# A two-layer decoder trunk: extra TensorE products of constants at eight places of a kernel

### Which function is being tuned?

```python
def reference(x, ...):
    for i in range(2):
        g_mix, w_in, b_f, mix_gain, w_out = mix_params[i]
        x = x + hybrid_mixer(rmsnorm(x, g_mix), w_in, b_f, mix_gain, w_out, cos, sin)
        h = rmsnorm(x, ffn_norms[i])
        x = x + (swiglu(h, *ffn_params[i]) if i % 2 == 0 else moe_swiglu(h, *ffn_params[i]))
    return rmsnorm(x, final_norm)

def hybrid_mixer(h, w_in, b_f, mix_gain, w_out, cos, sin):
    proj = h @ w_in                       # q, k, v of 16 heads and forget logits
    ...                                   # three causal mixers: 5, 5 and 6 heads
    ya, yb, yc = rmsnorm(o_a), rmsnorm(o_b), rmsnorm(o_c)      # with mix_gain
    return concatenate([ya, yb, yc], axis=-1) @ w_out

def moe_swiglu(h, w_router, we1, we3, we2):
    logits = x @ w_router
    top_val, top_idx = lax.top_k(logits, 2)
    gates = softmax(top_val)
    ...                                   # y += gate * ((silu(xb @ we1[e]) * (xb @ we3[e])) @ we2[e])
```

### What does the change do?

A helper that multiplies constants, called at eight places.

`keep_clock(count)` issues `count` float32 products of the identity with 512 columns of the constants, into bank 0, which nobody reads afterwards. It waits for nothing and signals nothing. `const` is float32, `WIDE` is 512.

```diff
--- before.py
+++ after.py
@@ -1123,6 +1123,11 @@
                         if t == TT - 1 and k % 2 == 1:
                             ins.then_inc(tr_done, 1)
 
+            def keep_clock(count):
+
+                for _ in range(count):
+                    pe.matmul(bank[0][:, :], ident, const[:, 0:WIDE], start=True, stop=True)
+
             def await_hT(stage):
                 pe.wait_ge(hT_done, 4 * stage + 4)
 
@@ -1159,7 +1164,10 @@
 
             def mixer(layer):
                 n0 = MIX0[layer]
+                if layer:
+                    keep_clock(3)
                 transpose_tokens(3 * layer, h_ready, 8 * layer, 2)
+                keep_clock(1)
 
                 def forget():
 
@@ -1276,6 +1284,7 @@
                             transpose_probs(i)
                         else:
                             values(i)
+                keep_clock(6)
                 transpose_tokens(3 * layer + 1, y_ready, 2 * layer, 1)
                 for c in range(D // WIDE):
                     for half in range(2):
@@ -1414,6 +1427,8 @@
                 return pe.value_load(counts[0:1, NE:NE + 1], min_val=0, max_val=S)
 
             def experts(pass_no):
+                if not pass_no:
+                    keep_clock(1)
                 pe.wait_ge(pick_ready, 2 * TT * pass_no + TT)
                 gather(0)
```

### Where does the old version spend its time?

One profiled execution on the slowest core, in us unless ns is written; L12 is line 12 of the kernel. 1 busy time (PEld: TensorE's weight loads), 2 busy tenths in 40 slices (PEclk: granted clock), 3 DMA queues, 4 the chain that ended last, 5 costly groups with the idle time before them and its releaser, 6 DMA issues.

```text
span 1618.7 us, 21282 instructions
## 1 busy us (share of the span) xinstructions
PE 1546.3 (96%) x7128; PEld 1200.1 (74%) x7128; DVE 1256.6 (78%) x1557; ACT 1020.5 (63%) x1237; POOL 18.7 (1%) x47
## 2 busy tenths in 40 slices
PE   5997999999899779999999999999999999999996
PEld 4776788888677657777777777777777777777774
DVE  5665754454566579989989989989989989988996
ACT  4453444444245337777777777777777777777774
POOL 0010000000001000000000000000000000000000
PEclk9997999999799779999999999999999999999998
DMA  9331555555332238989999989988988999998991
GB/s 368 110 127 65 193 185 182 182 182 182 117 130 105 70 113 314 369 333 348 361 351 348 369 334 350 372 333 342 379 336 340 378 351 336 361 359 344 358 367 74
DMA packets 61547, 437.69 MB, mean 270 GB/s; under 512 B 7220, under 2 KB 7220, under 8 KB 8884
## 3 DMA queue, kind: packets, MB, share of 16 engines
q1 hardware_dynamic: 60484, 433.31, 71.4%
q0 software_dynamic: 1008, 3.67, 0.6%
HBM read 435.91 MB, written 1.05 MB: 270 GB/s over the span
## 4 chain that ended last, share of the span: by engine, by line
PE 89%; DVE 7%; issue 2%; ACT 1%; DMA 1%; DVEq 0%; SPq 0%; ACTq 0%
PE bank L1136 27%; PE bank L1138 26%; PE bank L1137 26%; PE bank L1373 2%; DVE w_lo L351 2%; PE bank L1299 1%; PE bank L1384 1%; DVE hid L817 1%; ACT w_hi L346 1%; PE bank L1220 1%; PE bank L1233 1%; PE bank L1219 1%; DMA const<-in_const 1%; PE bank L1251 1%; PE bank L1250 0%
## 5 line engine op out<-in xcount | busy, mean ns | idle before, releaser
L351 DVE TENSOR_TENSOR w_lo<-raw,w_hi 128x1024 fp32r<-128x1024 f32 x820 | 986.7, 1223 | 226.1 <-ACT w_hi L346 211.7
L346 ACT CAST w_hi<-raw 128x1024 fp32r<-128x1024 f32 x820 | 854.7, 1051 | 417.8 <-PE bank L1138 417.5
L1136 PE MATMUL bank<-w_hi,hT_hi 128*112 128x512 f32 (+1 forms) x1376 | 553.8, 403 | 6.2 <-DVE hT_lo L741 2.9
L1138 PE MATMUL bank<-w_hi,hT_lo 128*112 128x512 f32 (+1 forms) x1376 | 544.7, 396 | 0.0
L1137 PE MATMUL bank<-w_lo,hT_hi 128*112 128x512 f32 (+1 forms) x1376 | 543.9, 395 | 0.0
L1136 PEld LDWEIGHTS bank<-w_hi,hT_hi 128*112 128x112 f32 (+1 forms) x1376 | 248.5, 181 | 79.8 <-issue 4.9
L1138 PEld LDWEIGHTS bank<-w_hi,hT_lo 128*112 128x112 f32 (+1 forms) x1376 | 248.0, 180 | 72.5
L1137 PEld LDWEIGHTS bank<-w_lo,hT_hi 128*112 128x112 f32 (+1 forms) x1376 | 248.6, 181 | 67.7
L1136 PE MATMUL bank<-w_hi,hidT_hi 128*112 128x512 f32 (+1 forms) x560 | 222.6, 398 | 4.2 <-DVE hidT_lo L948 4.2
L1138 PE MATMUL bank<-w_hi,hidT_lo 128*112 128x512 f32 (+1 forms) x560 | 221.4, 395 | 0.0
L1137 PE MATMUL bank<-w_lo,hidT_hi 128*112 128x512 f32 (+1 forms) x560 | 221.0, 395 | 0.0
(11 more groups left out here) (179 smaller groups left out, 740.9 us busy)
## 6 DMA issues: line engine op xcount, KB each, us to landing
raw<-in_l_experts SPq DMA_DIRECT2D x336, 1024.0 KB, 4.8
raw<-in_l_ffn SPq DMA_DIRECT2D x42, 1024.0 KB, 4.9
raw<-in_l_mix SPq DMA_DIRECT2D x32, 1024.0 KB, 4.9
const<-in_const SPq DMA_DIRECT2D x1, 1168.5 KB, 9.1
x_res<-in_x SPq DMA_DIRECT2D x1, 1024.0 KB, 4.9
gain<-in_l_norm_mix POOLq DMA_DIRECT2D x2, 512.0 KB, 6.5
gain<-in_l_mix_gain POOLq DMA_DIRECT2D x2, 512.0 KB, 6.0
gain<-in_l_norm_ffn POOLq DMA_DIRECT2D x2, 512.0 KB, 3.8
```

Of the source, the lines that this page charges most:

```text
L346: act.copy(w_hi[:, m % CUT_SLOTS, :], raw_half(m)).then_inc(hi_done, 1)
L351: dve.tensor_tensor(w_lo[:, m % CUT_SLOTS, :], raw_half(m), w_hi[:, m % CUT_SLOTS, :].bitcast(F32), ALU.subtract).then_inc(cut_done, 1)
L1136: pe.matmul(out, a_hi, hi, start=first, stop=False)
L1138: return pe.matmul(out, a_lo, hi, start=False, stop=last)
```

### How fast was the old version?

| | |
|---|---|
| time, median of 3 runs | 1619.97 us (1618.86 to 1621.32) |
| profiled execution | 1620.46 us, span 1618.7 us |
| PE busy | 1546.3 us (96% of the span) |
| PEld / DVE / ACT busy | 74% / 78% / 63% |
| mean granted TensorE clock | 0.974 |
| chain that ended last | PE 89%, DVE 7%, issue 2% |

### What was expected?

The prediction took TensorE, busy for 96% of the span, as the bound. Its terms, 1.9 + 0.8 + 1.3 = 4.0 us with every clock up, were counted at about 2.8, giving 1617.2 us, 8 times in 10 between 1614.6 and 1620.0.

### What happened to the run time?

The edit hardly moved the run time (-0.26%).

The kernel takes 1616.87 us, median of 14 runs (1612.61 to 1619.33), where the kernel before takes 1620.38 us in 14 runs (1618.86 to 1623.46). The ratio is 0.9974, with a 95% interval of 0.9965 to 0.9982: 4.2 us less, between 2.9 and 5.7. The profiled execution took 1616.81 us, its span is 1615.0 us, and its mean granted clock 0.986 instead of 0.974. Ratios are of fast runs: two of the kernel before's runs beside the experiments, of 3100 and 3934 us, were slow and are left out.

What follows compares the result with a forecast made beforehand.

Steps and rivals of the forecast that it cites:

- The price of a product: Each added float32 product counts as two records: 0.47 us at full clock, 0.85 at half, from steps between 512-column products.
- Start of layer 1: Before layer 1's mixer: eight half-clock products speed up, second transposes release ScalarE 0.2 us sooner; 1.9 us in all.
- The risk: At layer 1's start, waits of about 1.5 us remain on both sides of the first transposes.
- Mixer outputs: End of each mixer: six products fit the 5.95 us wait; about 0.4 us per layer, 0.8 in all.
- Router: Between layer 1's mixer and the experts: VectorE sets the pace; mask counts 0.6 and gather 0.7, 1.3 us together.
- The mask's counts: In the router stage: the mask counts may gain 0.6 us.
- The gather of the first expert's tokens: In the router stage: 5.73 us would become 3.9, but VectorE's memsets and a cut follow, so 0.7 is counted.
- Start of layer 0: Behind layer 0's first transposes, one added product: the prediction's sum has no term for it.
- The sum: Whole kernel: 1.9 + 0.8 + 1.3 = 4.0 us if every clock holds, counted at about 2.8 us.
- The way to slower: Half-clock products overrun their waits, some 0.7 us at each of a few places: about 1622 us, chance of slower 0.06.

### Why was the prediction right, and where it was off?

The kernel became 4.2 us faster by the ratio (2.9 to 5.7), 3.5 us by the medians: 1616.87 us, where the prediction said 1617.2 in a range of 1614.6 to 1620.0. The direction came out, and the size nearly: 2.8 us were forecast. The prediction gave 0.54 to the same time and 0.40 to a faster one without a border between the two; the measured gain is 0.26% and clear of zero. Several of its terms were off, though, and part of the agreement is luck, as the points below say.

The main cause is the granted clock: constants multiplied in a wait leave TensorE at full clock for the work behind it. With the same 24 products at the same places but 8 columns wide, the ratio was 1.0 (0.9991 to 1.0009) and the mean clock 0.973 to 0.975, as before; with 512 columns it was 0.983 to 0.988 in all 14 runs. By the medians the largest part lies at the start of layer 1: with the products there alone the kernel was 2.6 us faster (1.1 to 4.1), and in the profile the stretch between its feed-forward and its forget products fell from 15.31 to 13.49 us. The intervals overlap those of the mixer outputs alone (2.4 us faster to 0.3 slower) and the router alone (2.4 faster to 0.5 slower). The Trainium skill, in "TensorE: Matmul & The Clock Gate", section "HAM oscillation — how this bites in real kernels", describes the like for a kernel whose TensorE waits for DMA: the wait brings it back to half rate, and the burst behind it starts cold. The traces agree for waits on VectorE: behind waits of 2.83 and 1.55 us eight products of 512 columns went at steps of 0.43 us instead of 0.23.

Point by point:

- **The price of a product, 0.47 us at full clock and 0.85 at half: half of what it is.** The prediction took the steps of the weights' float32r products, 0.23 and 0.43 us, for the two records of a product of constants. The constants are multiplied as float32, and their records of 512 columns follow each other at 0.43 us at full clock (six in 2.57 us, where the next instruction came right behind them) and 0.85 us at half, so that a product takes 0.86 and 1.7 us. Three of them ahead of layer 1's transposes took 2.74 us at full clock and so nearly fill the wait of 2.83, where the prediction's price leaves some 1.4 us of it open: that they fit is luck. The six at the end of layer 0's mixer were to take at most 5.1 us; they took 6.28, partly at half clock, and the first transposes followed them without a wait.
- **Start of layer 1, 1.9 us if the clock holds, counted a little over half.** The size was right: 1.83, 1.82 and 1.83 us in three kernels whose profiled execution held the clock (products at both mixers' starts, at layer 1's alone, and only the three ahead of its transposes). The risk was real too: with the whole change, in the profiled execution, the clock fell between the two halves of the transposes, the product behind them held the first mixer product back by 0.49 us and the second by 0.96, and the stretch gained only 0.37 us. What the step left out is the 34 us behind it, where nothing is added. They took 32.3 to 32.5 us in all five profiles with products at the start, 34.0 in three of the five without. The difference is the clock, 0.95 over this stretch against 0.90: in the three it fell while the ten-column forget products ran. That the products at the start prevent this is not shown, as two of the kernels without them had 32.3 us and 0.95 as well.
- **Mixer outputs, 0.4 us a layer.** Measured 0.40 and 0.25 us in the profiles, and 0.43 and 0.26 with these products alone. The transposes fell from 3.67 us to two pieces of 1.04 and 1.09 us, but VectorE's normalisation and split end the waits, as the prediction said.
- **Router, 1.3 us if the clock holds.** Measured 1.48 us in the profile: 23.67 to 22.19, from the last mixer product to the first expert's first. The mask's counts gained 0.6 us, as forecast. The gather of the first expert's tokens fell from 5.73 to 3.77 us, and 0.71 of that arrived, where 0.7 was forecast, because the next wait for VectorE grew from 1.37 to 2.61 us. With the router's products alone the clock fell while the three ahead of the mask ran; they overran the mask by 1.20 us, and the stage gained 0.45 us only.
- **Start of layer 0: left out of the sum.** It had no term for the one product behind the first transposes. TensorE starts there from rest, and its sixteen transposes take 3.65 us, as long as sixteen at half clock elsewhere (3.67). In five of seven kernels without that product 7 to 11 of the first mixer products ran at half clock, costing 1.4 to 2.1 us, and in two none did; in the three with it at most two did. With the 25 us behind it, the start took 32.1 us on average without the product and 30.1 with it. By time alone the product was worth 0.6 us (2.1 less to 0.8 more), and three profiles are few: if it made no difference, all three would still fall among the five profiles that are nearly free of slow products once in twelve. So its worth stays open. The Trainium skill, in the same page, section "What's actually happening", states that the number of slow first products differs from run to run of one kernel. The traces agree: none in two executions and 7 to 11 in five, with the same code up to there but for a narrow product in one.
- **The sum, 4.0 us with every clock up, counted at 2.8.** It hides a scatter that is as large as the terms. At the end of layer 0's feed-forward, where a wait of 2.78 us for VectorE was left unfilled, the last 16.43 us took 17.68 in the profile of the whole change, and also 17.66 and 17.63 in two others. One profile therefore can't be read as the account of a change of 4 us. Over the profiles of all ten kernels (before, the whole change and eight variants) the averages with and without the products of a place differ by 2.0 us at layer 0's start, 1.0 at layer 1's start and 1.0 behind it, 0.4 and 0.4 at the outputs and 1.2 at the router: together about 6 us, more than was measured. How the 4.2 us divide between the starts, the outputs and the router is known only within the intervals above.
- **The way to slower** was overruns at half clock of some 0.7 us. They occurred (up to 0.96 us at the start of layer 1 with the whole change, 1.20 with the router's products alone), and an extra three products between the halves of layer 1's transposes lost 0.85 us at full clock, but with the whole change the places at which the clock held outweighed them.

### What carries over to other kernels?

Where an engine's work runs at half clock behind a wait, value the fill by the slow work behind the wait, and then see which other engine ends the next wait: that engine takes back most of the gain (here VectorE kept 1.25 of the 1.96 us by which the gather became shorter). Take the price of the fill from a record of the same instruction and type, at either clock: here a float32 product cost twice what the float32r products beside it suggested, and a fill that lasts longer than its wait delays the work behind it (0.85 us at full clock, 1.20 us at half). A gain of a few tenths of a per cent by way of the clock needs many runs and several profiles: compare the same pair of instructions in all of them before a difference is put down to the edit.

### What was not expected of the hardware?

The clock fell not only behind waits: in three profiles it fell while products of 10 columns ran one behind the other, and the wide products behind them went at steps of 0.43 us instead of 0.23. A float32 product of 512 columns took 0.86 us at full clock, nearly four steps of a float32r product of the same shape (0.23 us).

A single product of 512 columns, behind the transposes with which TensorE starts the kernel, went with at most two slow products behind it in three profiles of three, while 7 to 11 were slow in five of seven without it; by time its worth is open. And in kernels that are alike up to there (but for one narrow product) these first products differ between profiles by up to 2.1 us: the granted clock rose at other instructions, and the record shows no cause for it in the program.
